# Fox attention of a two-layer trunk: unnormalised probabilities turned, denominators spread by TensorE, one bias row in its own place

## The edit

- Tiles of probabilities are turned as the exponential leaves them. The normalisations of the 86 x 1024 tiles, on ScalarE and on DVE, are gone.
- The sums of the six units of a pair of heads are kept together. One reciprocal serves them (86 x 6). ScalarE writes each reciprocal across 64 columns of an 86 x 128 tile (`spread`, six instructions a pair), TensorE multiplies three such tiles by the identity (`reciprocals_across`), which gives the factors in the layout of the output, and DVE multiplies the pair's output tile (128 x 258) by them (`divide`). For the first six pairs this stands at a unit that the fillers choose (`recip_place`); for the last two at the end.
- The evictions of projections that stood behind `scores`/`values` of a unit come after the next unit's turned tile, and on DVE after the addition of the values.
- SyncE issues the next weight tiles between a unit's two modulation rows, and a unit later than before by the fillers.
- The bias row of the last head has a third place and is fetched by SyncE at unit 38, with no wait for an earlier head's exponentials.
- The fillers are laid over 38 units in place of 39, `TAIL` stays at 39, and the filler matmuls in the tail's turning go from `keep_busy` 4 to 1. The output projection's first steps take six of the eight blocks early in place of seven.

```diff
@@ -118,7 +118,8 @@
 FIRST_OPS = 8
-EARLY_OPS, EARLY_UNITS, FILL_UNITS, DOT_UNITS = 19, 5, 39, 39
+EARLY_OPS, EARLY_UNITS, FILL_UNITS, DOT_UNITS = 19, 5, 38, 39
+LAST_BIAS_UNIT = 38
 UNITS = QT * NH
@@ -184,7 +185,7 @@
-TAIL = 1 + max(n for n in range(UNITS) if any(fillers(n)))
+TAIL = 2 + max(n for n in range(UNITS) if any(fillers(n)))
@@ -192,26 +193,29 @@
-def normalise_on_dve(n):
-    return in_tail(n)
-def normalised(n, dve):
-    return sum(normalise_on_dve(i) == dve for i in range(n))
 def turn_bank(n):
     return 6 if in_tail(n) and (n - TAIL) % 2 else 4
+UNITS_P = 2 * QT
+def recip_place(p):
+    return next((n, fillers(n)[0][-1][0]) for n in range(UNITS_P * (p + 1), UNITS)
+                if fillers(n)[0] and 2 <= fillers(n)[0][-1][1] < KT - 1)
+RECIP_UNITS, RECIP_OPS = zip(*(recip_place(p) for p in range(KT - 2)))
 def outputs_at(n):
     i = n - (UNITS - UNITS_G)
-    if 0 <= i < UNITS_G // 2:
+    if 0 <= i < KT - 2:
         return [i]
-    return [KT - 2] if i == UNITS_G // 2 + 1 else []
+    return []
@@ -302,7 +306,9 @@
         PT = at("PT", [P, 2, KT, W], F32R, 164.5)
-        bias = [at(f"bias{i}", [P, T], F32, kb) for i, kb in enumerate((193, 180.75))]
+        bias = [at(f"bias{i}", [P, T], F32, kb) for i, kb in enumerate((193, 180.75, 201.25))]
+        dn = at("dn", [P, 2, UNITS_P], F32, 180.625)
+        rd = at("rd", [P, 2, UNITS_P], F32, 180.6875)
         O = at("O", [P, KT, W], F32, 184.75)
...
@@ -553,14 +558,24 @@
             for n in range(UNITS):
-                for _ in range(min(sum(dots(n)), ADA_FFN - j)):
+                rows = min(sum(dots(n)), ADA_FFN - j)
+                if rows:
                     load_row(sp, j)
-                    j += 1
-                for o, k in sum(fillers(n), []):
+                if n == 1:
+                    load(ahead)
+                    ahead += 1
+                for o, k in sum(fillers(n - 1), []) if n else []:
                     if k == KT - 1 and (last_of_tile(o) or op_kind(o)[0] == "v" and op_kind(o)[2] == KT - 1):
                         for t in range(ahead, min(T_OUT_A, op_kind(o)[3] + (op_kind(o)[0] == "v") + 1 + AHEAD_A)):
                             load(t)
                             ahead = t + 1
+                if rows > 1:
+                    load_row(sp, j + 1)
+                j += rows
+                if n == LAST_BIAS_UNIT:
+                    sp.wait_ge(f_out, 16)
+                    sp.wait_ge(ada_step, ADA_FFN - 1)
+                    sp.dma_start(bias[2][0:QR], dF[NH - 1:NH, :].partition_broadcast(QR)[:, 0, :]).then_inc(bias_in[2], 16)
             sp.wait_ge(pj_ps, OPS)
@@ -570,6 +585,8 @@
                 for j in rows_after(t):
+                    if j == ADA_FFN:
+                        sp.wait_ge(s_max, UNITS)
                     if j == ADA_FFN + ROWS_F.index(3):
@@ -650,9 +667,22 @@
+            def recip_bank(p):
+                return op_bank(RECIP_OPS[p] + 1) if p < KT - 2 else 3 - (p - KT + 2)
+            def reciprocals_across(p):
+                pe.wait_ge(rd_spread, p + 1)
+                b = recip_bank(p)
+                for r in range(QT):
+                    last = pe.matmul(bank(b, r * QR, r * QR + QR), rd_wide[r][0:QR], id_f[0:QR, 0:QR], start=True, stop=True)
+                last.then_inc(recip_ps, 1)
             def project(o, k):
                 kind, pg, part, t = op_kind(o)
+                if k == 0 and o - 1 in RECIP_OPS:
+                    pe.wait_ge(o_div, RECIP_OPS.index(o - 1) + 1)
                 if k == 0:
...
@@ -718,8 +747,8 @@
                 if in_tail(n) and n + 2 < UNITS:
-                    keep_busy(b, 0, 4)
-                pe.wait_ge(p_readyD if dve else p_readyA, normalised(n, dve) + 1)
+                    keep_busy(b, 0, 1)
+                pe.wait_ge(p_exp, n + 1)
                 for kt in range(keys_of(n) // P):
@@ -839,6 +868,10 @@
                     project(*s)
+                if n in RECIP_UNITS:
+                    p = RECIP_UNITS.index(n)
+                    pe.wait_ge(pj_lo, RECIP_OPS[p])
+                    reciprocals_across(p)
                 if not in_tail(n):
@@ -847,16 +880,22 @@
                     turn(n + 1)
+                if n == UNITS - 1:
+                    pe.wait_ge(p_exp, UNITS)
+                    reciprocals_across(KT - 2)
                 if n >= UNITS - 2:
                     pe.wait_ge(p_exp, UNITS - 1)
-                    out_steps(0, n - (UNITS - 2), range(KT - 1))
+                    out_steps(0, n - (UNITS - 2), range(KT - 2))
                 if n % QT == QT - 1:
                     values(n // QT)
                 for s in c:
                     project(*s)
-            keep_busy(6, 0, 7)
+            reciprocals_across(KT - 1)
+            for m in range(2):
+                out_steps(0, m, (KT - 2,))
+            keep_busy(6, 0, 5)
             for m in range(KT):
@@ -1038,18 +1077,14 @@
                     act.wait_ge(tp_ps, n - 1)
+                if n % UNITS_P == 0 and n >= 2 * UNITS_P:
+                    act.wait_ge(rd_done, n // UNITS_P - 1)
                 keys = keys_of(n)
                 A(Pr[0:QR, n % 2, 0:keys], banks2(2 * (n % 2))[0:QR, 0:keys], ACT.Exp,
-                  bias=nm[0:QR, n % 2:n % 2 + 1], accum_out=dn[0:QR, n % 2:n % 2 + 1]).then_inc(p_exp, 1)
+                  bias=nm[0:QR, n % 2:n % 2 + 1], accum_out=dn[0:QR, n // UNITS_P % 2, n % UNITS_P:n % UNITS_P + 1]).then_inc(p_exp, 1)
                 h, r = divmod(n, QT)
-                if r == QT - 1 and h + 2 < NH:
+                if r == QT - 1 and h + 2 < NH - 1:
                     load_bias(h + 2)
-            def normalise(n):
-                i = n % 2
-                act.wait_ge(rd_done, n + 1)
-                keys = keys_of(n)
-                A(Pr[0:QR, i, 0:keys], Pr[0:QR, i, 0:keys], ACT.Identity, scale=rd[0:QR, i:i + 1]).then_inc(p_readyA, 1)
@@ -1067,8 +1102,18 @@
+            def spread(p):
+                act.wait_ge(rd_done, p + 1)
+                if p:
+                    act.wait_ge(recip_ps, p)
+                for e in range(2):
+                    for r in range(QT):
+                        last = A(rd_wide[r][0:QR, HD * e:HD * e + HD], mean_w[0:QR, 0:HD], ACT.Identity,
+                                 scale=rd[0:QR, p % 2, QT * e + r:QT * e + r + 1])
+                last.then_inc(rd_spread, 1)
             def out_high(hp):
-                act.wait_ge(o_add, 2 * hp + 2)
+                act.wait_ge(o_div, hp + 1)
                 A(Os[:, hp, 0, :], O[:, hp, :], ACT.Copy).then_inc(os_hi, 1)
...
@@ -1090,20 +1134,24 @@
                     act.dma_start(dF, bias16[0:NH]).then_inc(f_out, 16)
+            c = []
             for n in range(UNITS):
+                turned_high(n)
+                if n % UNITS_P == UNITS_P - 2 and n < UNITS - 2:
+                    spread(n // UNITS_P)
+                for o in ended(c):
+                    project_high(o)
                 a, b, c = fillers(n)
-                turned_high(n)
                 for o in ended(a):
                     project_high(o)
-                if n + 1 < UNITS and not normalise_on_dve(n + 1):
-                    normalise(n + 1)
                 if n + 2 < UNITS:
                     exponentials(n + 2)
-                for o in ended(b):
-                    project_high(o)
+                if n == UNITS - 1:
+                    spread(KT - 1)
+                    out_high(KT - 2)
                 if n % QT == QT - 1:
                     low_values(n // QT)
-                for o in ended(c):
+                for o in ended(b):
                     project_high(o)
@@ -1362,24 +1410,29 @@
                 dve.wait_ge(s_ps, n + 1)
-                if h:
+                if h == NH - 1:
+                    dve.wait_ge(bias_in[2], 16)
+                elif h:
                     dve.wait_ge(bias_in[h % 2], 16 * (h // 2 + h % 2))
                 else:
                     dve.wait_ge(bias_first, 1)
-                V_.tensor_tensor_reduce(s, s, bias[h % 2][0:QR, 0:keys], 1.0, NEG, ALU.add, ALU.max, mx[0:QR, i:i + 1]).then_inc(s_max, 1)
+                V_.tensor_tensor_reduce(s, s, bias[2 if h == NH - 1 else h % 2][0:QR, 0:keys], 1.0, NEG, ALU.add, ALU.max, mx[0:QR, i:i + 1]).then_inc(s_max, 1)
                 dve.wait_ge(s_max, n + 1)
                 V_.tensor_scalar(nm[0:QR, i:i + 1], mx[0:QR, i:i + 1], -1.0, None, ALU.mult).then_inc(nm_done, 1)
-            def reciprocal(n):
-                i = n % 2
-                dve.wait_ge(p_exp, n + 1)
-                V_.reciprocal(rd[0:QR, i:i + 1], dn[0:QR, i:i + 1]).then_inc(rd_done, 1)
-            def normalise(n):
-                i = n % 2
-                dve.wait_ge(rd_done, n + 1)
-                keys = keys_of(n)
-                V_.tensor_scalar(Pr[0:QR, i, 0:keys], Pr[0:QR, i, 0:keys], rd[0:QR, i:i + 1], None, ALU.mult).then_inc(p_readyD, 1)
+            def reciprocal(p):
+                dve.wait_ge(p_exp, UNITS_P * (p + 1))
+                if p >= 2:
```

(42 more changed lines are left out.)

## The program it belongs to

```python
def _forgetting_attention(h, w_in, b_f, w_o):      # h (1, 1024, 1024), 16 heads of 64
    proj = h @ w_in
    q, k, v = ...                                  # each (B, S, 16, 64)
    F = jnp.cumsum(jax.nn.log_sigmoid(proj[..., 3 * D_ATT:] + b_f), axis=1)
    ...
        s = jnp.einsum('bqhd,bkhd->bhqk', qi, k) / math.sqrt(64)
        s = s + Fi[..., None] - F_k[:, :, None, :]
        s = jnp.where(kpos[None, :] <= qpos[:, None], s, NEG)
        p = jax.nn.softmax(s, axis=-1)
        return jnp.einsum('bhqk,bkhd->bqhd', p, v)
    ...
    return o @ w_o
```

## Baseline

| | |
|---|---|
| time, median of 3 runs | 843.46 us (832.5 to 879.32) |
| profiled execution, own time | 832.95 us |
| its span on the slowest core (core 2) | 831.2 us |
| spans of the 8 cores | 821.5 to 831.2 us |
| TensorE busy | 774.9 us, 93% |
| DVE busy | 564.7 us, 68% |
| ScalarE busy | 409.1 us, 49% |
| GpSimd busy | 344.5 us, 41% |

### Its profile

One profiled execution on the slowest core, in us unless ns is written; L12 is line 12 of the kernel. 1 busy time (PEld: TensorE's weight loads), 2 busy tenths in 40 slices (PEclk: granted clock), 3 DMA queues, 4 the chain that ended last, 5 costly groups with the idle time before them and its releaser, 6 DMA issues.

```text
span 831.2 us, 15294 instructions; the slowest of 8 cores (821.5 to 831.2 us)
## 1 busy us (share of the span) xinstructions
PE 774.9 (93%) x5871; PEld 719.7 (87%) x5871; DVE 564.7 (68%) x1160; ACT 409.1 (49%) x786; POOL 344.5 (41%) x443
## 2 busy tenths in 40 slices
PE   7599998999899899997899999999999999999996
PEld 5368787897788779976899999999999999999996
DVE  1797587788888788887546987777675284566401
ACT  4535364455555555564355766665444762333300
POOL 0003454047305522208793999999996000000000
PEclk9989999999999989999899999999999999999998
DMA  8961345556555664518540866766988995699900
GB/s 242 340 212 52 124 142 184 180 181 206 172 177 162 193 191 150 170 48 294 199 177 13 298 227 204 247 229 209 302 303 257 322 334 188 190 334 325 347 11 26
DMA packets 48760, 169.61 MB, mean 204 GB/s; under 512 B 5680, under 2 KB 8112, under 8 KB 48560
## 3 DMA queue, kind: packets, MB, share of 16 engines
q1 hardware_dynamic: 46760, 161.63, 59.5%
q10 hardware_dynamic: 1928, 7.00, 2.7%
HBM read 168.03 MB, written 0.59 MB: 203 GB/s over the span
## 4 chain that ended last, share of the span: by engine, by line
PE 50%; POOL 18%; DVE 12%; DMA 9%; issue 7%; ACT 4%; SPq 1%; DVEq 0%; ACTq 0%; POOLq 0%
PE banks L626 46%; POOL splB L602 15%; DMA ada_first<-in_ada_t 3%; DVE ada_first L1284 2%; DMA bias<-scratch_f 2%; DMA ada_raw<-in_ada_t 2%; DVE banks L1369 2%; PE banks L726 2%; POOL splA L602 2%; DMA rawA<-in_w_stream 1%; DVE ada_raw L1284 1%; ACT K L1025 1%; POOL splA L598 1%; DVE X L1309 1%; PE banks L641 1%
## 5 line engine op out<-in xcount | busy, mean ns | idle before, releaser
L602 POOL TENSOR_TENSOR splB<-rawB,splB 128x256 fp32r<-128x256 f32 x248 | 226.0, 949 | 20.5 <-ACT splB L968 19.9
L1284 DVE CUSTOM_DVE_ANT_0 ada_raw<-ada_raw,cb,modb 128x1024 f32<-128x1024 f32 x96 | 133.4, 1394 | 8.3 <-DMA ada_raw<-in_ada_t 8.0
L598 POOL TENSOR_SCALAR splA<-rawA 128x256 fp32r<-128x256 f32 x80 | 38.5, 507 | 223.8 <-PE banks L626 192.6
L626 PE MATMUL banks<-H,splA 128*128 128x512 f32 (+1 forms) x576 | 128.1, 368 | 0.4 <-POOL splA L602 0.4
L626 PE MATMUL banks<-H,splB 128*128 128x258 f32 x1056 | 126.8, 282 | 1.4 <-DVE cG L1538 0.7
L626 PEld LDWEIGHTS banks<-H,splB 128*128 128x128 f32 x1056 | 126.2, 189 | 1.8 <-issue 0.9
L626 PEld LDWEIGHTS banks<-H,splA 128*128 128x128 f32 x576 | 95.6, 194 | 16.2 <-issue 1.0
L1042 ACT ACTIVATE Pr<-banks,nm 86x1024 f32<-86x1024 f32 (+1 forms) x48 | 51.8, 1080 | 93.8 <-DVE nm L1371 93.8
L626 PE MATMUL banks<-splA,H 128*128 128x256 f32 x672 | 92.9, 290 | 5.1 <-DVE splA L1279 4.7
L626 PEld LDWEIGHTS banks<-splA,H 128*128 128x128 f32 x672 | 85.6, 194 | 7.7 <-DVE splA L1279 5.4
L968 ACT ACTIVATE splB<-rawB 128x1024 fp32r<-128x1024 f32 x71 | 74.5, 1052 | 22.9 <-DMA rawB<-in_w_stream 21.5
(11 more groups left out here) (144 smaller groups left out, 1199.5 us busy)
## 6 DMA issues: line engine op xcount, KB each, us to landing
ada_raw<-in_ada_t SPq DMA_DIRECT2D x96, 512.0 KB, 6.6
rawC<-in_w_stream SPq DMA_DIRECT2D x82, 512.0 KB, 12.8
rawB<-in_w_stream SPq DMA_DIRECT2D x78, 512.0 KB, 5.6
rawA<-in_w_stream SPq DMA_DIRECT2D x22, 512.0 KB, 6.6
ada_first<-in_ada_t SPq DMA_DIRECT2D x8, 1024.0 KB, 16.8
bias<-scratch_f ACTq DMA_DIRECT2D x15, 344.0 KB
X<-in_x_t SPq DMA_DIRECT2D x4, 1024.0 KB, 15.3
X<-in_x_t SPq DMA_DIRECT2D x1, 1032.0 KB, 10.3
```

The source lines that it names most:

```text
L598: last = pool.tensor_scalar(to[:, 0, q], raw[:, q], 1.0, 1.0, ALU.mult, ALU.mult)
L602: last = pool.tensor_tensor(to[:, 1, q], raw[:, q], to[:, 0, q].bitcast(F32), ALU.subtract)
L626: last = pe.matmul(dst, stat, mov, start=start, stop=stop)
L1284: V_.tensor_tensor_reduce(raw, raw, cb[:], 1.0, modb[:, b:b + 1], ALU.mult, ALU.add, mods[:, b:b + 1]).then_inc(ada_step, 1)
```

## A guess before measuring

It took DVE and one late transfer to bound the tail, TensorE the units before, GpSimd the ConvFFN. Tail gain 11 us, plus 1 to 2 us before it after winning back 3.5: 832 - 12.5, about 820 us, range 808 to 834.

## Measured

About level: a run takes 0.41% more time than it did.

| | before | after |
|---|---|---|
| median | 834.01 us (6 runs) | 836.76 us (6 runs) |
| ratio to before, 95% interval | | 1.0041 (1.003 to 1.0053) |
| profiled execution, own time / span | 832.95 / 831.2 us | 836.56 / 834.8 us |
| spans of the 8 cores | 821.5 to 831.2 us | 824.9 to 834.8 us |

The kernel became slower by 0.4%, where 820 us had been forecast. Executions in which TensorE's granted clock was lower on the cores of one or both dies are left out of every ratio, and two kernels of the experiments were run a second time, since in their first profile the clock was 0.905 to 0.93 on six of the eight cores; of the first time only the traces up to 430 us are used.

The account below looks back on a forecast made before the run.

Parts of the forecast that it names:

- the estimated 3.5 us of added matmuls: Before the tail, where TensorE is nearly always busy: six times three added matmuls cost an estimated 3.5 us.
- ScalarE losing its normalisation and tile loads ahead of rows: Before the tail: ScalarE's 1.11 us a unit and the earlier loads win back the added matmuls and 1 to 2 us more.
- 11 us to the tail: Last units of the first attention, with no projection left to fill TensorE: gain of 7 + 5 - 1 = 11 us.
- 7 for DVE without the normalisation: Tail: DVE loses 0.91 + 0.16 us a unit, 8.5 us over eight units; TensorE becomes the limit, some 7 us remain.
- 5 for the bias: Tail: the last bias row, asked for earlier into its own place, removes a stall of about 5 us.
- 1 back: Tail: the last divide before the output projection and three small matmuls a pair cost back 1 us.
- 3.5 us a unit for DVE and 2.9 for TensorE: Tail: DVE's work per unit before the change, near 3.5 us, and TensorE's own with the shorter filler, about 2.9 us.
- the first term: Tail: the 7 us gain from taking the normalisation and a reciprocal off DVE.
- The two terms: Tail: 7 us from DVE's lighter work and 5 us from the earlier bias, added together.
- The strongest other way: Filled units: rearranged evictions make TensorE wait for banks, half a microsecond at each of 39 units; 840 us; slower by over 2% 0.07.
- an earlier TensorE is passed on: Behind the attention: GpSimd paces the ConvFFN but idles 14.46 us before 452.68 us, so TensorE's gain carries through.
- 12.5 had been forecast: Whole kernel: total gain of 12.5 us, taken from 832 us to give about 820 us.

## Looking back

### Why the prediction was wrong

The forecast was 820 us; the kernel took 836.76 us, 0.4% more than before.

**The main cause.** In the changed kernel three weight tiles are issued back to back within one unit, because the fillers were laid over 38 units in place of 39; with two raw slots the third waits about 10 us for the split of the first, and the modulation rows queued behind it reach DVE 8 us late, DVE's eviction comes late, and TensorE stops for 7 us and is granted a lower clock (0.74 from 200 to 215 us). With that one tile issued one unit later and nothing else changed the kernel took 827.2 us, a ratio of 0.9923 to the kernel before in place of 1.0041: 1.2%, or 9.8 us. The kernel before, given only the new order of rows and tiles, took 828.51 us (0.9945); given the 38 units as well, 831.73 us (0.999), and showed the same 8 us wait. So neither the new arithmetic nor the later evictions are needed for the stop. The whole loss takes the new order and the 38 units together: the order by itself helps the kernel before, and the changed kernel with the old order of rows and tiles took 830.07 us (0.9941), with a wait of 1.8 to 8.5 us by core. The stop costs both kernels the same where it happens, 8.3 and 8.5 us on the mean of the cores; the kernel before wins part of it back in its tail.

**The step that failed.** The prediction said that before the tail the estimated 3.5 us of added matmuls would be won back with 1 to 2 us more, "ScalarE losing its normalisation and tile loads ahead of rows". It took the loads' new order for a gain without writing out which tile falls into which unit. Instead of 1 to 2 us earlier, unit 39, the first of the tail, was turned 12.0 us later on the mean of the eight cores. The tile alone is 11.1 us of that, measured at the end of the projections (373.7 us, against 362.5 with the tile moved); with it moved unit 39 came 0.9 us later than before, so the forecast gain is not there even then. Before the tail TensorE had waited only 1.3 us in all for a tile that ScalarE normalised, so ScalarE's 28 us less of work had little to give. What TensorE did wait for, DVE's addition of the values, 12.0 us in all, fell to 3.2 us (slowest cores, 95 to 372 us); which of the new orders did that wasn't tried.

**The tail.** The prediction gave 11 us to the tail: 7 for DVE without the normalisation, 5 for the bias, 1 back. From the turning of unit 39 to the output projection it shrank by 9.9 us on the slowest cores, 43.2 to 33.3, a tenth less than forecast. That agreement is partly luck. By the prediction's own figures, 3.5 us a unit for DVE and 2.9 for TensorE, the first term would be some 5 us over eight units and not 7. And since the fillers end a unit earlier, unit 38, now without projections, stands before the point where this count starts: the kernel before with the new order and 38 units, which has neither the new arithmetic nor the earlier bias, already shows 35.0 us there against 43.6 (means of the cores). Counted from the last projection, with 38 units in both, the tail shrank from 46.2 to 39.1 us. The two terms don't add as written either. In the kernel with 46.2 us no core waits for the last bias row, though it is fetched as before, so the 7 us come from the new arithmetic and the new orders and not from a wait for the row. With the new arithmetic and the bias still fetched as before the stretch was 46.0 us, with DVE waiting 1.1 to 8.2 us for the row, and with the old order of rows and tiles as well 41.6. A faster DVE mostly reaches the late bias sooner. Most of the gain needs the bias moved.

**The strongest other way** named late evictions, half a microsecond at each of 39 units. The total went that way, but not by it: TensorE's one long wait for an eviction (7 us) sits at one unit and goes when the tile is moved.

**Behind the attention.** The prediction held that an earlier TensorE is passed on, since GpSimd idles 14.46 us before it paces the ConvFFN. Part of that idle time was used up, 8.65 us of it are left: GpSimd started 16 us after the last projection in place of 5, because its first tile landed 15 us after issue behind the bias on SyncE's queue, and it was still splitting when DVE made the ConvFFN's input. DVE's two-input instructions took 0.95 to 1.03 us in place of 0.48, the step 13.76 us in place of 8.84, and the stretch from the ConvFFN's first matmul to the end 393.1 us in place of 390.9. With the bias alone put back on ScalarE's queue GpSimd's first tile landed after 5.7 us and the stretch took 390.8 us. This costs some 2 to 3 us, and is paid out of the 7 us that the early bias wins. The Trainium skill, page "SBUF — State Buffer", section "SBUF: two separate sides", says that VectorE instructions with two SBUF inputs and GpSimd instructions that read SBUF take turns at one shared pair of ports, held for the whole instruction. By that rule the trace agrees: both kinds of DVE instruction here read two tensors from SBUF, and all are short again from 447.89 us, when GpSimd has stopped at 447.57.

**What stays open.** With that tile moved the kernel stands at 827 us, 7 above the forecast. On the means of the cores it is 6.1 us shorter than before, where 12.5 had been forecast: 0.9 us later at unit 39 in place of 1 to 2 earlier, 10.2 us won in the tail in place of 11, 0.8 us lost from the output projection's start to the ConvFFN and 2.5 us behind, in place of nothing. That the 2.5 us are the slower input step is shown only by the two runs with the bias back on ScalarE's queue, which took 390.8 and 390.9 us for that stretch. The matmuls that spread the reciprocals wait 4.3 us in three places for DVE to free a bank; that is read from one core's trace and wasn't tried by itself.

### What to carry to other kernels

When a count that only spreads work is changed (here 39 units to 38), write out the issue order of the in-order queue that hangs on it and look for more loads in a row than there are buffers: the one too many waits for a transfer and a conversion just begun, and all behind it wait too. An order of transfers is good or bad for one placement, so test it in both. And an engine that is told to start later than before (here GpSimd) will finish its backlog on somebody else's time: ask which instructions share its ports then.

### What the runs showed that was not expected

- The new order of rows and tiles is worth 0.55% to the kernel before (0.9945), and costs, in the changed kernel, 1% against the old order (1.0041 against 0.9941).
- One row of 4 KB spread over 86 partitions (344 KB), put on SyncE's queue ahead of eight weight tiles of 512 KB, had the first tile land 15.1 us after its issue; with the row on ScalarE's queue, issued later, it was 4.8 us (kernel before) and 5.7 us. The row itself took 18.55 us in the chain when it went behind the tiles (kernel before).
- An 8-column DVE instruction with two SBUF inputs took 0.57 us beside a busy GpSimd and 0.17 us without it: it pays with a wait of some 0.4 us, though its own work is next to nothing.
